# Base copies of the gate sums moved from ScalarE's queue to SyncE's, the bias load and one panel split reordered

**Profiler page.** How to read it: one execution, slowest core, us unless ns; L and a number is a source line. 1 busy time by engine, 2 the same in 40 slices (tenths; PEclk the granted TensorE clock), 3 DMA queues, 4 the chain that set the end, 5 groups by cost and what they waited for, 6 DMA issues and landing times.

```text
span 1436.1 us, 23128 instructions
## 1 busy us (share of the span) xinstructions
PE 1409.6 (98%) x8993; PEld 1253.0 (87%) x8993; DVE 1112.2 (77%) x1613; ACT 796.4 (55%) x1136; POOL 92.1 (6%) x105
## 2 busy tenths in 40 slices
PE   9998899999999999999999999999999999999997
PEld 7878798988899999999987778778888989899896
DVE  4868677696799789879866776967655797978888
ACT  5436566634666366456644555535434866657474
POOL 0101010000100000000000000000000010000100
PEclk9999999999999999999999999999999999999999
DMA  8998986543637767576152333223211867585851
GB/s 326 280 332 219 292 219 170 169 143 103 185 119 181 220 164 189 164 204 169 42 183 88 118 101 118 74 74 118 71 48 59 230 187 214 150 246 133 237 144 74
DMA packets 63975, 235.49 MB, mean 164 GB/s; under 512 B 7256, under 2 KB 7768, under 8 KB 63236
## 3 DMA queue, kind: packets, MB, share of 16 engines
q1 hardware_dynamic: 46752, 167.01, 34.1%
q0 software_dynamic: 12096, 43.52, 17.1%
q10 hardware_dynamic: 5028, 23.59, 4.6%
HBM read 231.96 MB, written 31.23 MB: 183 GB/s over the span
## 4 chain that ended last, share of the span: by engine, by line
PE 86%; DMA 7%; issue 3%; DVE 2%; ACT 1%; POOL 0%; ACTq 0%; SPq 0%; POOLq 0%; DVEq 0%
PE ps L2362 27%; PE ps L2364 27%; PE ps L2363 27%; DMA gate_sums<-gates_dram 3%; DMA gate_sums<-gate_sums 3%; DMA stage<-gate_sums 1%; PE ps L2526 1%; PE ps L4034 1%; PE ps L2541 1%; PE ps L3934 1%; POOL gate_sums L2253 0%; PE ps L2414 0%; ACT ga L958 0%; DMA tables<-tables_dram 0%; DVE y L3727 0%
## 5 line engine op out<-in xcount | busy, mean ns | idle before, releaser
L2363 PE MATMUL ps<-hl,wh 128*128 128x256 f32 (+1 forms) x832 | 276.5, 332 | 0.0
L968 ACT ACTIVATE wh<-stage 128x1024 fp32r<-128x1024 f32 x147 | 154.8, 1056 | 216.8 <-PE ps L2364 182.2
L2362 PE MATMUL ps<-hh,wh 128*128 128x512 f32 (+1 forms) x760 | 260.0, 342 | 0.7 <-DVE wl L1502 0.6
L2364 PE MATMUL ps<-hh,wl 128*128 128x512 f32 (+1 forms) x760 | 256.3, 337 | 0.0
L1502 DVE TENSOR_TENSOR wl<-stage,wh 128x1024 fp32r<-128x1024 f32 x146 | 177.9, 1222 | 67.9 <-ACT wh L968 67.7
L2363 PEld LDWEIGHTS ps<-hl,wh 128*128 128x128 f32 x832 | 158.2, 190 | 13.5
L2362 PEld LDWEIGHTS ps<-hh,wh 128*128 128x128 f32 x760 | 144.3, 190 | 18.5 <-issue 4.0
L2364 PEld LDWEIGHTS ps<-hh,wl 128*128 128x128 f32 x760 | 144.3, 190 | 15.6
L3022 ACT ACTIVATE wh<-raw 128x1024 fp32r<-128x1024 f32 x75 | 78.6, 1054 | 52.6 <-PE ps L2364 44.1
L3614 DVE TENSOR_TENSOR wl<-raw,wh 128x1024 fp32r<-128x1024 f32 x75 | 90.8, 1222 | 20.1 <-ACT wh L3022 20.0
L1937 DVE TENSOR_TENSOR wl<-raw,wh 128x1024 fp32r<-128x1024 f32 (+1 forms) x75 | 88.8, 1187 | 22.3 <-ACT wh L1281 21.9
(11 more groups left out here) (518 smaller groups left out, 3783.2 us busy)
## 6 DMA issues: line engine op xcount, KB each, us to landing
stage<-stream_dram SPq DMA_DIRECT2D x110, 512.0 KB, 3.4
raw<-up_dram SPq DMA_DIRECT2D x64, 512.0 KB, 7.7
raw<-down_dram SPq DMA_DIRECT2D x52, 512.0 KB, 6.0
gate_sums<-gates_dram ACTq DMA_DIRECT2D x24, 512.0 KB, 11.2
stage<-gate_sums SPq DMA_DIRECT2D x24, 512.0 KB, 5.8
stage<-gates_dram SPq DMA_DIRECT2D x18, 512.0 KB, 6.2
raw_sum<-up_dram SPq DMA_DIRECT2D x16, 512.0 KB, 3.4
raw_sum<-up_dram POOLq DMA_DIRECT2D x16, 512.0 KB, 8.9
```

Of the source, the lines that this page charges most:

```text
L968: A(parts_of(b, p)[0], b.stage[:, p.stage, :], ACT.Copy).then_inc(s.hi_ready, 1)
L2362: MM(out, wh, xh, start=start, stop=False, skip_group_check=True)
L2363: MM(out, wh, xl, start=False, stop=False, skip_group_check=True)
L2364: return MM(out, wl, xh, start=False, stop=stop, skip_group_check=True)
```

**Old kernel.**

| what | value |
|---|---|
| median of 3 runs | 1437.34 us (1435.81 to 1437.82) |
| the profiled execution | 1437.82 us, span 1436.1 us, mean granted clock 0.996 |
| TensorE busy | 1409.6 us (98%) |
| VectorE / ScalarE / GpSimd busy | 1112.2 / 796.4 / 92.1 us |
| DMA, mean | 164 GB/s, 235.49 MB |

**Reference program.**

```python
h = rmsnorm(x, attn_norm_g[l])
z = h @ w_in[l]
gates = jax.nn.sigmoid(h @ w_gate[l] + b_gate[l])          # w_gate: 1024 x 3072
...
s = jnp.einsum('bqhcd,bkhcd->bhcqk', qi, k) * scale        # 4 heads, 2 score maps each
s = s + bias.transpose(2, 0, 1)[None, :, None]             # bias by distance, per head
s = jnp.where((rel >= 0)[None, None, None], s, -1e30)
p = jax.nn.softmax(s, axis=-1)
a = p[:, :, 0] - lam * p[:, :, 1]
...
merged = g_a * (y_a @ proj_a[l]) + g_b * (y_b @ proj_b[l]) + g_c * (y_c @ proj_c[l])
```

**Patch.** The 24 base copies of the gate sums are issued by SyncE, four for each group, in between the loads of panels 9 to 16, instead of by ScalarE in three lots of eight; from the third group on, SyncE first waits until the copies of the groups before have landed. The write of the bias lines over all partitions follows directly after the exponential of lambda. The bias tile of head i is loaded at the start of head i and no longer in the middle of head i-1. VectorE splits panel first+1 ahead of the scores of the query blocks 2 and 3, and ScalarE does the exponentials of block 3 ahead of the copy of product P6.

```diff
--- before.py
+++ after.py
@@ -818,8 +818,18 @@
         sp.wait_ge(s.lo_ready, before + 1)
         sp.dma_start(b.stage[:, row % RING, :], stream[stream_row(row)]).then_inc(s.load[row % RING], 16)
 
+    def sum_bases(g):
+        if g % 2 == 0 and g:
+            sp.wait_ge(s.gate_bases.sem, s.gate_bases.at(64 * g))
+        for product, r in SUM_BASE.items():
+            sp.dma_start(dram["gate_sums"][g, GATE_SUM[product]],
+                         dram["gates"][g, r]).then_inc(s.gate_bases.sem, 16)
+
+    bases = {9: 0, 10: 1, 12: 2, 13: 3, 15: 4, 16: 5}
     for row in range(2 * RING, P_GATE):
         load_row(row, row - RING)
+        if row in bases:
+            sum_bases(bases[row])
     for row in range(P_GATE, P_PROJ):
         g, product = gate_item(row)
         if product in GATE_SUM:
@@ -985,14 +995,6 @@
 
 
 
-    def sum_bases(pair):
-        if pair:
-            act.wait_ge(s.gate_bases.sem, s.gate_bases.at(128 * pair))
-        for g in (2 * pair, 2 * pair + 1):
-            for product, r in SUM_BASE.items():
-                act.dma_start(dram["gate_sums"][g, GATE_SUM[product]],
-                              dram["gates"][g, r]).then_inc(s.gate_bases.sem, 16)
-
     act.wait_ge(s.steps, 1)
     AR(b.pick[:, 0:16:5], b.expo[:, 0:4], ACT.Copy, scale=-2.0)
     AR(b.pick[:, 1:16].rearrange("p (h n) -> p h n", n=5)[:, :, 0:4],
@@ -1026,8 +1028,6 @@
     hi(Panel(P_U + 1 + RING))
     act.wait_ge(s.evac, E_U + 2)
     A(b.u[:, 1, :], b.u[:, 1, :], ACT.Gelu).then_inc(s.u_ready, 1)
-    act.wait_ge(s.lines_set, 1)
-    sum_bases(0)
     hi(Panel(P_VA + RING))
     hi(Panel(P_VA + 1 + RING))
     act.wait_ge(s.evac, E_VA + 2)
@@ -1036,12 +1036,16 @@
 
     act.wait_ge(s.line_done, 1)
     A(b.lines[0:HEADS, 0:T], b.ps[0:HEADS, 4, :], ACT.Copy).then_inc(s.line_copied, 1)
+    act.wait_ge(s.lines_set, 1)
     act.wait_ge(s.line_copied, 1)
     act.dma_start(line_dram, b.lines[0:HEADS, :]).then_inc(s.lines_out, 16)
     hi(Panel(P_POOL + 1 + RING))
     act.wait_ge(s.lam_dots, 1)
     A(b.lam_e, b.lam_d, ACT.Exp).then_inc(s.lam_exps, 1)
 
+    act.wait_ge(s.lines_out, 16)
+    act.dma_start(scratch.rearrange("h (p j) -> h p j", p=P),
+                  line_dram.unsqueeze(1).to_broadcast([HEADS, P, LINE])).then_inc(s.lines_out, 16)
 
     def gx_done(name):
         act.wait_ge(s.gx_dve.sem, s.gx_dve.at(GX_DVE.index(name) + 1))
@@ -1072,15 +1076,10 @@
         if u < RING:
             gate_gain(2 * u)
             gate_gain(2 * u + 1)
-            if u == 2:
-                act.wait_ge(s.lines_out, 16)
-                act.dma_start(scratch.rearrange("h (p j) -> h p j", p=P),
-                              line_dram.unsqueeze(1).to_broadcast([HEADS, P, LINE])).then_inc(s.lines_out, 16)
         elif u == 6:
             gate_hi("X11")
         elif u == 7:
             gate_hi("S1")
-            sum_bases(1)
     for u in range(4):
         hi(Panel(P_V + u + RING))
         if u == 0:
@@ -1154,12 +1153,10 @@
 
     for i in range(4):
         first = gate_panel(i, P1).index + RING
-        if i == 0:
-            act.dma_start(b.bias[:], bias_tile(scratch, i)).then_inc(s.bias_in, 16)
         if i:
+            act.wait_ge(s.scored, 8 * i)
             act.wait_ge(s.score_done, 8 * i)
-        if i == 1:
-            sum_bases(2)
+        act.dma_start(b.bias[:], bias_tile(scratch, i)).then_inc(s.bias_in, 16)
         act.wait_ge(s.evac, E_K + 4)
         AR(b.qh[:], b.qk[:, i, :], ACT.Copy, scale=0.125).then_inc(s.qk_hi, 1)
         AR(b.kh[:], b.qk[:, 4 + i, :], ACT.Copy).then_inc(s.qk_hi, 1)
@@ -1179,11 +1176,8 @@
         if i == 0:
             gate_hi("X12")
         exps(i, 2)
+        exps(i, 3)
         gate_copy(i, P6)
-        exps(i, 3)
-        if i < 3:
-            act.wait_ge(s.scored, 8 * i + 8)
-            act.dma_start(b.bias[:], bias_tile(scratch, i + 1)).then_inc(s.bias_in, 16)
         hi(Panel(first + 2))
         if i == 0:
             gate_hi("X22")
@@ -1788,11 +1782,11 @@
         score_pair(i, 0, 0, (b.bias, b.bias))
         score_pair(i, 1, 0, (b.bias, b.bias))
         lo(Panel(first))
-        for qb in (2, 3):
-            score_pair(i, qb, 0, (b.bias, b.bias))
         lo(Panel(first + 1))
         if i == 0:
             gate_rest_of("X12")
+        for qb in (2, 3):
+            score_pair(i, qb, 0, (b.bias, b.bias))
         lo(Panel(first + 2))
         if i == 0:
             gate_rest_of("X22")
```

**Predicted.** TensorE was taken to bound the kernel, busy in 1409.6 of 1436.1 us. Terms -4.2 - 1.5 - 1.5 + 1 + 1.7 = -4.5 us gave 1433 us, between 1424 and 1442.

**After the run.** The kernel now needs 1.5% more time.

The changed kernel takes 1458.66 us, median of 4 (1453.9 to 1460.66), against 1436.81 us before: 1.0147 times as long, 95% interval 1.012 to 1.0175, so 21.9 us slower. The profiled execution took 1460.26 us, its span is 1458.2 us (before: 1436.1), its mean granted clock 0.991 (before: 0.996). Timed again in a later set, the same kernel took 1458.87 us.

The account below looks back on a forecast made before the run.

Parts of the forecast that it names:

- the first sixteen issues stand under a full TensorE and give nothing: Base copies issued in 70-112 us, where TensorE is busy 42.00 of 42 us: moving their issues gains nothing.
- the strongest way to be slower, a slip in the chain of sums: Copies share the panel loads' queue, first sums start about 10 us later, summed panels up to 8 us late: 1445 us; slower 0.20.
- what is won by taking the copies away from ScalarE, -4.2 us, and from the loads behind, -1.5 us: Head 1's scores: 2.5 us wait plus about 1.7 us clock; transposes: half the longest wait of 3.3 us, from late panels.
- 15.1 us for all waits: TensorE's gate-stage waits: 6.7 us differences, 5.9 us transposes' low parts, 2.5 us one head's scores; the most removable, besides clock.
- the swapped orders, -1.5 us: VectorE's earlier panel split lets a load start sooner: half of the longest wait for the differences, 3.1 us, counted as won.
- the bias tile loaded just before its use, +1 us: In the gate stage, the bias now loads just before its use: 1 us charged as a cost.
- the early spread of the bias lines, not counted: The prediction names no term for this spread; other new waits are taken at 1.7 us, an estimate.

**Why the prediction was wrong.**

**The main cause.** The kernel got 21.9 us slower mostly because panel loads came late to a TensorE that had been full. In the profiled executions TensorE waits 32.8 us in the gate stage where it waited 15.9, and the same 8993 matmuls keep it busy for 1414.6 us instead of 1409.6, at a mean granted clock of 0.991 instead of 0.996: 16.9 + 5.0 us of the 22.1 us by which the span grew. Of the waiting, 16.6 us are new and lie between 90 and 132 us, ahead of the loop over the attention heads (called the hole below).

With the 24 base copies alone moved to SyncE's queue, the kernel took 1445.87 us against 1437.1: 8.8 us of the 21.9. The panel loads then share one queue with 12.6 MB of copies and the median load in 28-112 us takes 14.1 us to land instead of 10.0 (17.3 in the changed kernel); TensorE waits 10.7 us ahead of the head loop. The other 12.8 us come from the reordering. One part is an earlier transfer of 3840 KB, the spread of the bias lines, into the same crowded stretch: put back to its old place it gives 7.8 us back and the waiting ahead of the head loop falls from 16.6 to 10.5 us. With the reordering alone and the copies in their old places there is no such waiting, so the early spread only lengthens what the moved copies make. The rest is two orders and a just-in-time load in the head loop, where TensorE waits 16.2 us instead of 8.4 with the copies alone.

With the copies alone moved, it is the queue and not SyncE's waits for landed copies: without these waits the kernel took 1444.45 us, with the same 10.6 us of waiting. And it is the queue more than the volume: with the copies as early but on ScalarE's queue the median of ten was 1440.47 us, and in the profiled execution (1437.87 us) loads landed in 10.3 us and TensorE waited 2.2 us there. Four of those ten took 1443.6 to 1446.0 us, close to the time on one queue, so the volume is not free either.

**Step: the first sixteen issues stand under a full TensorE and give nothing.** This is the step that failed: the copies moved into that stretch cost 10.7 us of TensorE waiting there, 16.6 with the rest of the change. The prediction looked at who pays for the issue (ScalarE, with time to spare) and not at what stands behind it in the new queue. A full TensorE with DMA engines at 0.99 was read as a place where nothing can be won; it was a place where much could be lost. The trace of before had the warning: ScalarE already waited 7.92 us for one panel load there, near 75 us.

**Step: the strongest way to be slower, a slip in the chain of sums.** The prediction named the shared queue, but followed the wrong transfer. The sums did slip: the fourth accumulating DMA was issued at 84.69 us instead of 62.69. But TensorE shows no wait for a summed panel. The chain to its longest wait (7.8 us) runs over a plain panel load, 25.25 us from issue to landing, then the high part, then VectorE, which was busy 13.93 of 14 us in 118-132 to work off what had come late. The forecast of that branch was 1445 us, by luck the time of the copies alone.

**Step: what is won by taking the copies away from ScalarE, -4.2 us, and from the loads behind, -1.5 us.** Right in mechanism. With the copies alone moved, TensorE's waiting outside the new hole fell from 15.9 to 8.4 us, and the scores' wait of 2.5 us was gone. These 7.5 us were then overpaid by the hole of 10.7 us and by the clock: before, 0.79 was granted in 152-160; with the copies alone moved, 157-172 ran at 1.00, but 90-106 at 0.89 and 118-132 at 0.76, with TensorE idle 4.3 and 6.4 us there. (The prediction's 15.1 us for all waits left out two small ones of 0.8 us together; nothing hangs on it.)

**Step: the swapped orders, -1.5 us.** Wrong in sign. Put alone on the kernel before they cost 3.3 us between the medians (ratio 1.0018, 1.0008 to 1.0028). VectorE's earlier split of the panel goes with shorter waits for differences and transposes, by 2.2 and 1.0 us, but it puts 1.2 us of work ahead of the scores of blocks 2 and 3 (2.4 us in head 0, where a second operation goes with it), and the copy of product P6, which TensorE needs, now stands behind two exponentials of 0.7 us each. In head 0 that copy starts at 130.45 us instead of 125.86, and the waits for it are 5.7 us in three heads. The prediction priced VectorE's swap alone, gave ScalarE's no term, and did not look at what the copy feeds. The two swaps were not tried apart.

**Step: the bias tile loaded just before its use, +1 us.** Too small. With the tile loaded a head ahead again the kernel took 1452.80 us instead of 1458.66. In the changed kernel the tile of head 2 (counted from 0) took 9.3 us to land and VectorE waited 4.2 us for it. Of the 5.9 us, 3.3 are seen in the heads' waits; the rest goes with a smaller hole ahead of them (12.2 us instead of 16.6), for which this edit gives no reason.

**Step: the early spread of the bias lines, not counted.** With it put back to 60 us, and all else as changed, the kernel took 1450.85 us: 7.8 us less, and a hole of 10.5 us instead of 16.6. Issued at 46 us it stands among the loads and copies that already crowd the DMA engines.

**Why the queue counts.** The panel loads landed after 10.3 us (median, 28-112 us) beside the copies on the other queue, and after 14.1 us among them on their own. The Trainium skill, page "DMA: Bandwidth & Descriptors", section "Queues, rings and completion order", says that SyncE and ScalarE each own one row of rings on the same 16 DMA engines, and that an engine goes round robin between the rows that have work. By that rule, a load that shares its row with copies shares one turn with them, and the traces agree. The same page of the Trainium skill, section "Issuing engines are not separate DMA queues", says that issuing from several engines saves only the sequencer's time, "which is usually small relative to the DMA itself". Here the measurement differs and decides: 1440.47 us on two queues, 1445.87 on one.

**What stays open.** The parts undone one by one give back 7.8, 5.9 and 10.7 us, 24.4 together, where the reordering costs 12.8. That they pay for each other in part (a late tile may hide behind other waits) is likely and was not shown. Partly the hole itself moves: 16.6 and 16.5 us in two sets of the changed kernel, 12.2 and 12.0 in two kernels that differ from it only behind the hole. The cause of that was not found. It goes with the time at which SyncE, held by its wait for landed copies, issues the next ones (83.2 us in the changed kernel, 81.9 and 80.1 in the other two); what the changed kernel does without that wait was not measured. So the shares of the head loop's parts are known to a few microseconds only. The two claims that the swapped orders cost and that copies among the loads make the hole don't hang on it. Open too is why the copies on ScalarE's queue gave two groups of times, 1437.8 to 1440.6 us and 1443.6 to 1446.0 us.

**What to carry to other kernels.**

Before a DMA issue is moved to an idle engine, look at the other transfers of that engine's queue. In this kernel, with the DMA engines busy all the time (a share of 0.97 to 1.03 in 50-106 us), bulk copies put between the loads of a prefetch stream delayed them whether the sequencer waited or not, and the same copies on another queue did so much less. A stage in which the bottleneck engine is full and the DMA engines are too is not a free place to move transfers into: here the bytes moved stayed the same, and the copies took the place of loads. When an engine's order is swapped to bring one result forward, follow the result that goes back a place to who needs it.

**What the runs showed of the hardware that was not expected.**

- A small transfer behind large ones on one queue: a bias tile of 256 KB behind eight copies of 512 KB took 18.6 us to land; the four such tiles of the same stage took 2.7 to 9.8 us in the kernel before.
- Issuing can block: one copy issued on ScalarE's queue right behind the spread of 3840 KB took 9.68 us to issue, where the median base copy takes 0.61 us, and with the seven issues behind it ScalarE stood idle for 13.74 us.
- Holding SyncE until copies had landed cost next to nothing in the kernel with the copies alone moved: 26.5 us of such waits removed changed the time from 1445.87 to 1444.45 us, within the intervals.
